# Two of four page groups of a sampled sequence transposed by VectorE and scored by 32x32 tiles; convolution and bonus moved to GpSimd

## The chip, the cores and the metric

The kernel runs on one core of a Trainium2 chip. The metric is the time on the device in microseconds; smaller is better. Before the change it is 2939.01 us, the median of 3 runs (2934.83 to 2949.97). A difference of some 0.5% is about what runs of this kernel can tell from none. All numbers of the kernel are float32.

## What is computed

One inference step of a decoder of two layers. 1024 prompt tokens (8 tiles of 128) go through each layer together with 8 sampled sequences of 4 new tokens each, whose past of 8192 positions lies in a paged cache. A layer projects its input, runs three mixers side by side (latent attention, an RWKV-7 recurrence, a short convolution), projects back, and ends in a mixture of 32 experts. Cut to what the change touches:

```python
# sampled sequences: attention over the cache (128 latent + 32 rotary values a key)
def _mla_sample(q_lat, q_rope, ckv, kr, ckv_pages, kr_pages, page_table):
    ckv_past = ckv_pages[page_table].reshape(bd, -1, MLA_KV_RANK)
    kr_past = kr_pages[page_table].reshape(bd, -1, MLA_ROPE_DIM)
    s_past = (jnp.einsum('bqhc,bkc->bhqk', q_lat, ckv_past)
              + jnp.einsum('bqhr,bkr->bhqk', q_rope, kr_past)).astype(jnp.float32) * ATTN_SCALE
    ...
    pr = jax.nn.softmax(jnp.concatenate([s_past, s_new], -1), -1).astype(ckv.dtype)
    return (jnp.einsum('bhqk,bkc->bqhc', pr[..., :n_past], ckv_past)
            + jnp.einsum('bhqk,bkc->bqhc', pr[..., n_past:], ckv))
# prompt tiles: the same over the prompt's own keys, causal, one block of 128 queries at a time
# recurrence: S <- S(diag(w) - kk^T (a*kk)) + v k^T, y = S r, then a group norm of y and
bonus = (jnp.sum(r * k * r_k, -1, keepdims=True) * v).reshape(b_, t_, RWKV_DIM)
out = (yn + bonus) * g
# convolution of width 3
padded = jnp.concatenate([buf0.astype(p.dtype), gate_c * u], 1)
y = conv_w[0] * padded[:, 0:t_]
for j in range(1, CONV_WIDTH):
    y = y + conv_w[j] * padded[:, j:j + t_]
return gate_b * y
```

## The kernel before

**Stages.** Per layer: a projection, the attention stage, the output projection with the router, and the experts. Only the attention stage changes in substance. It has a first slot, seven slots alike and a last one. In slot i four things run woven into one another: the recurrence of prompt tile i (`x`), the prompt attention of tile i-1 (`t`), what is left of tile i-1 (`w`), and the attention of sampled sequence i (`b`) over its 8192 cached keys. At the slot's end, the seam, tile i+1 (`y`) is begun.

**Order.** Every engine has its own program, and its order is written out by hand: functions `slot`, `end_of_slot`, `seam` and `first_slot` stand once for each engine (for TensorE at L1644, L1618, L1581, L1591; for VectorE `slot` at L3138 and `end_of_slot` at L3102; for ScalarE `end_of_slot` at L2315). Engines wait for one another on counters: `act_b.at(k, "k3")` is the count at which ScalarE has done step k3 of sequence k. Lists such as `PE_SATT`, `ACT_SATT`, `DVE_SATT` (from L185) repeat the order of steps so that the counts can be worked out ahead. An engine runs its instructions strictly in this order, so a wait holds up all that stands behind it.

**The two halves of a slot.** The front half is the prompt attention of tile i-1 over 2, 4, 6 or all 8 blocks of keys, woven with grams, squarings and inverses of the recurrence up to the product rr(2). The back half is `end_of_slot`: the rest of the recurrence in the order off1, off2, mv, off3, wt, u(0), st(0), u(1), st(1), and between these the sequence's scores and values.

**Scores of a sequence (TensorE, class Sample, L1505).** The 64 pages of 128 keys come in 4 groups g of 16 pages (`ckvr[g]`, loaded by GpSimd's indirect DMAs, keys in rows). `keys` (L1514) transposes 4 pages with a product with the identity; 16 such batches make a sequence, k0 to k15. ScalarE copies each batch from PSUM to `kT` (L2227). `scores` (L1526) works on half a group: for the first half it lays the rotary part of the whole group into PSUM with one 128x128 product against the block-diagonal rotary queries `qrbd` (`krT4[g % 2]` holds the rotary keys, transposed by VectorE in `ropes`, L2989), and then adds the latent part in four products of 32 output rows and 256 columns each. `both` (L1541) is two batches of `keys` and the `scores` of the half group before. An fp32 product is two passes of the array; the trace counts them as two instructions.

**After the scores.** VectorE takes the masked copy to `pS` with the maximum (`s`, L2997), joins the maxima of four row blocks (`max`, L3006), ScalarE takes the exponentials (`exp`, L2231), VectorE turns them in 32x32 blocks (`turned`, L3020), TensorE multiplies them with the pages (`v`, L1547), VectorE adds the result up (`o`). ScalarE's `p` (L2203) and VectorE's `s` (L2966) do the same for the prompt attention.

**VectorE's other work in the back half.** Copies of u, y and off1, the products kk of the next tile (L2639), rows of the next tile, rotary transposes 2 and 3, the convolution (`conv_first` L2901, `conv_rest` L2908), the bonus (`z`, L2939), and the state (`st`). GpSimd's main loop (L912) issues the page loads, powers for the norms, and the rotary loads 2 and 3 in `later_pages` (L850).

**Memory.** `grams` is a buffer of ten 512-column pieces for the recurrence's 64x64 grams of 4 heads, half of each piece in use; the convolution's temporaries lie in free halves.

## Time and profile before

| | before |
|---|---|
| median of the runs | 2939.01 us |
| span of the profiled execution | 2909.1 us |
| busy TensorE, VectorE, ScalarE, GpSimd | 2670.6, 1358.0, 799.2, 648.3 us |

The span runs from the first to the last instruction of the profiled execution; 29.9 us lie between it and the median of the runs. PE is TensorE's products, PEld its weight loads (beside the products), DVE is VectorE, ACT ScalarE, POOL GpSimd, SP the engine that issues most DMAs. Each layer's attention stage takes the parts of the span in which ScalarE and VectorE are busy five to seven tenths of the time; in between lie the projection, the output and the experts.

### The profile page before, as it was taken

The page shows a single profiled execution, that of the slowest core. Times are in us where ns is not written, and L with a number is a line of the kernel's source. Part 1 is how long each engine was busy: PE and PEld are TensorE (multiplying, and loading weights), DVE is VectorE, ACT ScalarE, POOL GpSimd, SP SyncE. Part 2 cuts the span into 40 slices and gives each one's busy share as a digit, 9 for nine tenths or more (in the row PEclk, how much of TensorE's full clock was granted, in tenths as well). Part 3 has the DMA queues.
Part 4 walks back from the last instruction along what each step waited for, and adds up shares of the span by engine and source line. Part 5 has one row for each costly group of instructions (what it writes and reads, how often), then busy time and mean ns, then how long its engine had stood idle before and what let it go on. Part 6 is the DMA issues. An engine that isn't in the chain of part 4 may idle for free.

```text
span 2909.1 us, 56004 instructions
## 1 busy us (share of the span) xinstructions
PE 2670.6 (92%) x22234; PEld 1459.2 (50%) x22234; DVE 1358.0 (47%) x3828; ACT 799.2 (27%) x1905; POOL 648.3 (22%) x664
## 2 busy tenths in 40 slices
PE   7999899999999959999599998999999997799996
PEld 4445666666655523333244456666666554233332
DVE  4313777666643552222451247677665536322224
ACT  0111455555532101111111014555555210011113
POOL 1000211111100045555320001111111000555543
PEclk9999999999999969999799998999999998899998
DMA  7112433332242549999661133334322326599985
GB/s 299 74 37 53 163 101 109 115 99 83 83 152 81 216 156 360 365 360 329 231 231 58 35 106 116 124 98 121 98 94 80 144 75 265 196 364 357 363 307 209
DMA packets 171814, 502.23 MB, mean 173 GB/s; under 512 B 48388, under 2 KB 89608, under 8 KB 146344
## 3 DMA queue, kind: packets, MB, share of 16 engines
q1 hardware_dynamic: 105624, 321.28, 32.1%
q0 software_dynamic: 50240, 120.23, 12.1%
q10 hardware_dynamic: 15696, 57.15, 4.9%
q8 instruction: 181, 2.97, 0.4%
q14 instruction: 73, 0.60, 0.1%
HBM read 629.15 MB, written 86.89 MB: 246 GB/s over the span
## 4 chain that ended last, share of the span: by engine, by line
PE 78%; DVE 10%; DMA 3%; ACT 3%; DVEq 2%; issue 2%; POOL 0%; POOLq 0%; SPq 0%; ACTq 0%
PE ps L964 70%; PE ps L961 8%; ACT PT L1924 1%; DVE S_all L2972 1%; DVE grams L2470 1%; DMA xd<-o_x 1%; DMA c_x<-xd 1%; ACT S_all L2206 1%; DVEq L2973 1%; DMA l_b<-ybd,dga 1%; DVE negm L2974 0%; DVE uu L2470 0%; DVE krT L2995 0%; DVE r_e L2470 0%; DVE t L2470 0%
## 5 line engine op out<-in xcount | busy, mean ns | idle before, releaser
L964 PE MATMUL ps<-w_slots,xbT 128*64 128x512 f32 (+1 forms) x2048 | 457.4, 599 | 19.0 <-DVE xbT L3429 19.0
L964 PE MATMUL ps<-hT,w_in 128*128 128x512 f32 x896 | 392.0, 595 | 1.2 <-ACT hT L1924 1.2
L867 POOL DMA_INDIRECT xb<-xd,idall x256 | 256.1, 1000 | 144.7 <-issue 80.4
L964 PEld LDWEIGHTS ps<-w_slots,xbT 128*64 128x64 f32 x2048 | 144.0, 138 | 286.7 <-issue 267.4
L964 PEld LDWEIGHTS ps<-hT,w_in 128*128 128x128 f32 x896 | 167.9, 190 | 203.3 <-issue 199.9
L3429 DVE STREAM_TRANSPOSE xbT<-xb 128x1024 f32<-128x1024 f32 x64 | 79.7, 1245 | 357.2 <-DMA xb<-xd,idall 355.0
L964 PE MATMUL ps<-w_out,o_mixT 128*128 128x512 f32 (+1 forms) x640 | 240.0, 555 | 1.4 <-DVE o_h L3235 1.3
L964 PE MATMUL ps<-w_slots,hidT 128*64 128x512 f32 (+1 forms) x1024 | 231.8, 593 | 4.7 <-ACT hidT L1924 2.6
L1924 ACT ACTIVATE kT<-ps 128x512 f32<-128x512 f32 x256 | 138.5, 593 | 128.0 <-PE ps L961 128.0
L964 PE MATMUL ps<-grams 64*64 64x64 f32 (+1 forms) x3536 | 143.1, 228 | 21.9 <-DVE grams L2470 20.0
L964 PE MATMUL ps<-kcat,qcat 96*128 96x512 f32 (+3 forms) x384 | 154.4, 511 | 8.4 <-DVE negm L2974 8.4
L961 PE MATMUL ps<-cst,S_all 128*128 128x128 f32 x832 | 137.7, 285 | 19.8 <-ACT PT L1924 15.7
L964 PEld LDWEIGHTS ps<-w_slots,hidT 128*64 128x64 f32 x1024 | 80.0, 137 | 145.6 <-issue 136.9
L799 POOL TENSOR_TENSOR lnt<-lnt,cst 128x1 f32<-128x1 f32 x36 | 37.3, 1036 | 517.3 <-DVE lnt L2479 517.3
L964 PEld LDWEIGHTS ps<-w_out,o_mixT 128*128 128x128 f32 (+1 forms) x640 | 97.9, 175 | 106.6 <-issue 101.4
L2530 DVE TENSOR_SCALAR stage<-ps,omu 128x512 f32<-128x512 f32 x32 | 24.0, 749 | 270.8 <-PE ps L964 270.8
L1924 ACT ACTIVATE PT<-ps 128x512 f32<-128x512 f32 (+3 forms) x208 | 102.2, 491 | 170.7 <-PE ps L961 132.4
L964 PEld LDWEIGHTS ps<-grams 64*64 64x64 f32 (+1 forms) x3536 | 123.3, 140 | 50.3 <-issue 37.8
L2972 DVE CUSTOM_DVE_ANT_0 S_all<-ps,window 128x256 f32<-128x256 f32 (+7 forms) x128 | 96.5, 754 | 104.9 <-PE ps L964 104.8
L2206 ACT ACTIVATE S_all<-S_all,negm 128x256 f32<-128x256 f32 (+7 forms) x128 | 98.9, 773 | 153.2 <-DVE negm L2974 153.0
L1924 ACT ACTIVATE yb<-ps 128x512 f32<-128x512 f32 x64 | 38.2, 597 | 367.7 <-DMA ybd<-yb 319.6
L961 PEld LDWEIGHTS ps<-cst,S_all 128*128 128x128 f32 x832 | 91.8, 141 | 72.7 <-ACT PT L1924 33.7
(439 smaller groups left out, 4088.4 us busy)
## 6 DMA issues: line engine op xcount, KB each, us to landing
w_slots<-in_w_gu SPq DMA_DIRECT2D x64, 2048.0 KB, 12.6
w_slots<-in_w_dn SPq DMA_DIRECT2D x64, 1024.0 KB, 6.8
ybd<-yb ACTq DMA_DIRECT2D x64, 512.0 KB, 8.3
pd<-stage SPq DMA_DIRECT2D x56, 256.0 KB, 2.5
w_in<-in_w_in SPq DMA_DIRECT2D x6, 2048.0 KB, 24.4
out_y<-c_h ACTq DMA_DIRECT2D x18, 512.0 KB, 2.8
o_mixT<-mixd SPq DMA_DIRECT2D x18, 512.0 KB, 3.7
xd<-o_x ACTq DMA_DIRECT2D x18, 512.0 KB, 2.8
```

Source lines behind the costliest of these rows:

```text
L799: return pool.tensor_tensor(x, x, mh.to_broadcast(shape), ALU.pow)
L867: pool.indirect_dma_start(xb[p % 2][:, 256 * q:256 * q + 256], None, x_quarters, bass.IndirectOffsetOnAxis(ap=idall[:, NE * q + p:NE * q + ...
L961: return pe.transpose(out, in_, ident[s, s])
L964: return pe.matmul(out, lhsT, rhs, start=start, stop=stop, skip_group_check=True)
L1924: return act.activation(out, in_, ACT.Copy)
L2206: self.done(act.activation(S_sb[h % 2][:, :keys], S_sb[h % 2][:, :keys], ACT.Exp, bias=negm[:, h:h + 1], scale=SCALE, accum_out=den[:, h:h ...
L2470: return dve.tensor_tensor(out, x, y, op)
L2530: dve.tensor_scalar(dst[:], src, omu[:, f:f + 1], None, ALU.mult)
L2972: dve.tensor_tensor_reduce(S_sb[h % 2][:, :keys], src, window[:, SEQ - keys:], 1.0, LOW, ALU.add, ALU.max, m8[:, h:h + 1])
L2973: dve.drain()
L3429: dve.transpose(xbT[p % 2][:].rearrange("p (c i t) -> p i c t", c=8, i=4), xb[p % 2][:].rearrange("p (i c t) -> p i c t", c=8, i=4)).then_ ...
```

## The change

- **Groups 0 and 1** of each sequence: VectorE transposes the keys in 32x32 blocks (`keys(g, part)`, four parts of 128x512 each) straight from `ckvr[g]` into `kTb`, in pieces laid into the front half of the slot. A block transpose leaves the latent's four quarters in different places, so TensorE scores with 32x32 tiles (`scores(g, part)`): 5 sets (four quarters of the latent and the rotary part) of 8 tiles with 256 columns, in two pieces (sets 0 and 1; 2, 3 and 4). The output of a group lies in two PSUM banks and its second half has its row blocks swapped, so `turned` takes three transposes for these groups.
- **Queries for this**: a new step `rep` copies the latent queries into four row strips (`qblk`), and the rotary queries are kept in four strips (`qrep`) in place of `qrbd`.
- **Groups 2 and 3** go the old way, with batches k0 to k7, singly or in pairs, into `kTb`; `late_scores(g, a_)` lays the rotary part with four 32x32 products of 512 columns in place of the one block-diagonal product.
- **TensorE's back half** is re-ordered, as are VectorE's and ScalarE's. The exponentials of group 2 move from the seam into the back half.
- **To GpSimd**: the prompt tiles' convolution (seven operations, between pages 3 and the rotary loads 2 and 3) and the bonus (two operations, ahead of the next first pages).
- **To ScalarE**: the copies u(0), u(1), y, one of off1's two, and kk (4 operations).
- **Maximum**: scores are multiplied by minus the scale in the masked copy and the minimum is taken, so the separate scaling (L2974) goes, and the combined maxima are copied where they were scaled.
- **Grams**: masks of a gram in one operation in place of two; pieces of 256 columns; `w_out` is loaded in another order, after the scores that still use its place.

In the diff, cut to its core, `end_of_slot` stands three times: for TensorE, ScalarE and VectorE, in this order.

```diff
-PE_SATT = "k0 k1 k2 k3 k4 k5 s0 k6 k7 k8 k9 s1 v0 k10 k11 k12 k13 s2 v1 k14 k15 s3 v2 v3".split()
-ACT_SATT = "k0 k1 k2 k3 k4 k5 k6 k7 e0 k8 k9 k10 k11 e1 k12 k13 k14 k15 e2 e3".split()
-DVE_SATT = "r0 r1 s0 m0 T0 r2 s1 m1 r3 o0 T1 s2 m2 o1 T2 s3 m3 o2 T3 o3".split()
+PE_SATT = "s0 k0 s1 v0 k1 k2 k3 v1 s2 k4 k5 k6 k7 s3 v2 v3".split()
+ACT_SATT = "k0 e0 k1 k2 e1 k3 k4 k5 e2 k6 k7 e3".split()
+DVE_SATT = "s0 m0 T0 s1 m1 r2 o0 T1 s2 m2 r3 o1 T2 s3 m3 o2 T3 o3".split()
+DVE_ATT = "1s0 1s1 1s2 1s3 1s4 1s5 1s6 2K0 1s7 1rden 1a 2r0 2K1 2r1".split()
+DVE_SATT0 = "r0 K0 r1 K1".split()
...
+            def conv(l, i):
+
+                def pf(col):
+                    return vec[:, col:col + 2].unsqueeze(2).to_broadcast([P, 2, P])
+                k, n = ("a", l, i), l * TILES + i + 1
+                pool.wait_ge(cv_in, 16 * (l * NPT + i + 1))
+                pool.tensor_tensor(cvp, cvp, cvx[:, 2:4], ALU.mult)
+                pool.drain()
+                pool.tensor_tensor(cvy, cvp[:, :, 0:P], pf(V_CW), ALU.mult)
+                for j in (1, 2):
+                    pool.tensor_tensor(cvt, cvp[:, :, j:j + P], pf(V_CW + 2 * j), ALU.mult)
+                    pool.drain()
+                    pool.tensor_tensor(cvy, cvy, cvt, ALU.add)
+                    pool.drain()
+                pool.wait_ge(mixC_out, 16 * n)
+                pool.tensor_tensor(mixC[:, 2:4], cvy, cvx[:, 0:2, LEAD:], ALU.mult).then_inc(pool_a.sem, pool_a.mark(k, "conv"))
+
+            def bonus(l, i):
+
+                k = ("a", l, i)
+                pool.wait_ge(act_a.sem, act_a.at(k, "mv"))
+                pool.tensor_tensor(mix[:].rearrange("p (h v) -> p h v", h=RH), tokm[:, 0:2, :].rearrange("p f (a v) -> p (f a) v", a=2), bc(bon[:], [P, RH, 64]), ALU.mult)
+                pool.drain()
+                pool.tensor_tensor(mix[:], mix[:], rows[:, R_LXB:R_LXB + 256], ALU.add).then_inc(pool_a.sem, pool_a.mark(k, "z"))
...
+                def rep(self):
+
+                    pe.wait_ge(dve_m.sem, dve_m.at(("proj", self.l), "F1.7"))
+                    pe.wait_ge(dve_a.sem, dve_a.at(self.k, "new"))
+                    for c in range(4):
+                        for j in range(4):
+                            m = mm(Q[c // 2][32 * j:32 * j + 32, 256 * (c % 2):256 * (c % 2) + 256], ident[:, 32 * c:32 * c + 32], qcurs[:], True, True)
+                    self.done(m, "rep")
...
+                def scores(self, g, part):
+
+                    if part == 0:
+                        pe.wait_ge(dve_b.sem, dve_b.at(self.k, f"K{g}"))
+                        if g:
+                            pe.wait_ge(dve_b.sem, dve_b.at(self.k, f"s{g - 1}"))
+                        elif self.b:
+                            pe.wait_ge(act_b.sem, act_b.at(("att", self.l, self.b - 1), "R"))
+                        else:
+                            pe.wait_ge(dve_a.sem, dve_a.at(("a", self.l, NPT), "st0"))
+                    else:
+                        pe.wait_ge(dve_b.sem, dve_b.at(self.k, f"r{g}"))
+                    keys = kTb[(g + 1) % 2].rearrange("p (a v c r) -> p a c v r", a=2, v=8, c=4)
+                    for c in ((0, 1), (2, 3, 4))[part]:
+                        for j in range(4):
+                            for a_ in range(2):
+                                i = (j + 2 * a_) % 4
+                                s, out = slice(32 * j, 32 * j + 32), Q[a_][32 * i:32 * i + 32, 0:256]
+                                if c < 4:
+                                    m = mm(out, qblk[s, c, self.b, :], keys[s, a_, c], c == 0, False)
+                                else:
+                                    m = mm(out, qrep[s, self.b, :], krT4[g % 2][s, 256 * a_:256 * a_ + 256], False, True)
+                    if part:
+                        self.done(m, f"s{g}")
...
+                def late_scores(self, g, a_):
+
+                    if a_ == 0:
+                        pe.wait_ge(dve_b.sem, dve_b.at(self.k, f"r{g}"))
+                        pe.wait_ge(dve_b.sem, dve_b.at(self.k, f"s{g - 1}"))
+                        for j in range(4):
+                            s = slice(32 * j, 32 * j + 32)
+                            mm(Q[0][s], qrep[s, self.b, :], krT4[g % 2][s], True, False)
...
             def end_of_slot(x, y, b, sample=None):
-                b.both(0)
+                b.scores(0, 0)
                 x.off1()
                 if sample:
                     sample.mixT()
-                b.both(1)
+                b.scores(0, 1)
                 x.off2()
-                b.both(2)
+                b.keys(0)
+                b.scores(1, 0)
                 x.mv()
                 x.off3()
-                b.both(3)
+                b.scores(1, 1)
                 x.wt()
-                b.both(4)
+                b.v(0)
+                b.keys(1)
                 x.u(0)
-                b.v(0)
-                b.both(5)
+                b.keys(2)
+                b.late_scores(2, 0)
                 x.st(0)
-                b.both(6)
+                b.keys(3)
+                b.v(1)
+                b.late_scores(2, 1)
                 x.u(1)
-                b.v(1)
-                b.both(7)
+                b.keys(4)
+                b.keys(5)
+                b.late_scores(3, 0)
                 x.st(1)
-                b.scores(7)
+                b.keys(6)
+                b.keys(7)
+                b.late_scores(3, 1)
                 seam(y, b)
...
             def end_of_slot(x, y, b, sample=None):
-                b.keys(0)
-                b.keys(1)
                 x.off1()
                 if sample:
                     sample.mixT()
                 y.th()
                 y.ssq()
+                x.off2()
+                b.keys(0)
+                x.mv()
+                b.exp(0)
+                x.wt()
+                b.keys(1)
+                x.u(0)
                 b.keys(2)
+                b.exp(1)
                 b.keys(3)
-                x.off2()
+                y.kk()
+                x.u(1)
                 b.keys(4)
                 b.keys(5)
-                x.mv()
+                b.exp(2)
                 b.keys(6)
                 b.keys(7)
-                b.exp(0)
-                x.wt()
-                b.keys(8)
-                b.keys(9)
-                b.keys(10)
-                b.keys(11)
-                b.exp(1)
-                b.keys(12)
-                b.keys(13)
-                b.keys(14)
-                b.keys(15)
+                x.y()
                 seam(y, b)
...
+                def keys(self, g, *parts):
+
+                    if 0 in parts:
+                        dve.wait_ge(ckv_in[g], 16 * (self.l * NB + self.b + 1))
+                        if self.b:
+                            dve.wait_ge(pe_b.sem, pe_b.at(("satt", self.l, self.b - 1), f"s{g + 2}"))
+                    for part in parts:
+                        s = slice(512 * part, 512 * part + 512)
+                        m = dve.transpose(kTb[(g + 1) % 2][:, s], flat(ckvr[g])[:, s])
+                    if 3 in parts:
+                        m.then_inc(dve_b.sem, dve_b.mark(self.k, f"K{g}"))
+
...
             def end_of_slot(x, y, b):
                 x.off1()
+                b.s(0)
                 x.off2()
+                b.max(0)
                 y.sg()
                 y.ssx()
-                y.kk()
-                b.s(0)
-                b.max(0)
                 x.off3()
-                x.z()
                 b.turned(0)
+                b.s(1)
+                b.max(1)
                 y.rows()
                 b.ropes(2)
-                x.conv_first()
-                b.s(1)
-                b.max(1)
-                x.u(0)
-                b.ropes(3)
                 b.o(0)
+                x.st(0)
                 b.turned(1)
-                x.st(0)
-                x.conv_rest()
                 b.s(2)
                 b.max(2)
-                x.u(1)
+                b.ropes(3)
                 b.o(1)
                 b.turned(2)
                 x.st(1)
                 b.s(3)
-                if x.i + 1 < NPT:
-                    x.y()
                 b.max(3)
-                if x.i + 1 == NPT:
-                    x.y()
                 seam(y, b)
 
             def slot(w, x, y, t, b):
@@ -3144,24 +3245,32 @@
                 x.kk2()
                 x.rkv_begun()
                 t.s(3)
+                b.keys(0, 0)
                 x.rkv_ended()
                 t.s(4)
                 w.hnx()
+                b.keys(0, 1)
                 x.gramD()
                 t.s(5)
+                b.keys(0, 2)
                 x.gram23()
                 x.sq(0)
                 t.s(6)
+                b.keys(0, 3)
                 x.gram4()
                 w.yn()
                 x.rr(0)
                 t.s(7)
+                b.keys(1, 0)
                 x.sq(1)
+                b.keys(1, 1)
                 x.rr(1)
                 t.rden()
+                b.keys(1, 2)
                 t.a()
                 b.ropes(0)
                 x.rr(2)
+                b.keys(1, 3)
                 b.ropes(1)
                 end_of_slot(x, y, b)
```

## Rows read from the trace of the kernel before

**Rows 1.** The page: busy times by engine, and the chain that ended last.

```profile
PE 2670.6 (92%) x22234; PEld 1459.2 (50%) x22234; DVE 1358.0 (47%) x3828; ACT 799.2 (27%) x1905; POOL 648.3 (22%) x664
...
PE 78%; DVE 10%; DMA 3%; ACT 3%; DVEq 2%; issue 2%; POOL 0%; POOLq 0%; SPq 0%; ACTq 0%
```

**Rows 2.** Windows: stretch, length, busy us (count) by engine, PEclk, DMA share, GB/s.

```profile
core 0 of [0], span 2909.1 us
...
1855.30:1881.00 25.70, 22.25 (x352) 15.86 (x348) 18.97 (x71) 13.94 (x39) 2.02 (x2) 1.00 0.20 45
2009.70:2045.00 35.30, 34.59 (x562) 24.69 (x558) 24.98 (x91) 19.08 (x52) 8.54 (x9) 1.00 0.50 165
...
2117.40:2158.30 40.90, 36.27 (x464) 25.80 (x460) 23.78 (x71) 21.86 (x47) 2.02 (x2) 1.00 0.14 34
```

**Rows 3.** TensorE's timeline, second layer's slot 4: start us, us, operation, [idle before].

```profile
2009.72 1.09 PE L961 MATMUL ps<-cst,ckvr 128*128 128x128 f32 x8
2011.52 0.68 PE L964 MATMUL ps<-cst,grams 64*64 64x64 f32 x16 [0.71 <-DVE grams L2470]
...
2014.00 1.02 PE L964 MATMUL ps<-krT,qrbd 128*128 128x512 f32 x2
2014.95 0.64 PE L964 MATMUL ps<-kT,qcurs 128*32 128x256 f32 x8
2015.52 1.15 PE L964 MATMUL ps<-grams 64*64 64x64 f32 x32
2016.60 1.09 PE L961 MATMUL ps<-cst,ckvr 128*128 128x128 f32 x8
2017.62 0.64 PE L964 MATMUL ps<-kT,qcurs 128*32 128x256 f32 x8
...
2037.71 0.37 PE L964 MATMUL ps<-th,wlora 64*128 64x128 f32 x1
```

**Rows 4.** The same view, gram products on four 64x64 tiles.

```profile
2135.05 0.46 PE L964 MATMUL ps<-l,ta 64*64 64x64 f32 x16
2135.33 0.41 PE L964 MATMUL ps<-ta,l 64*64 64x64 f32 x16
```

**Rows 5.** Timeline of VectorE in the same back half.

```profile
2018.44 0.69 DVE L3003 CUSTOM_DVE_ANT_0 PT<-ps,window 128x512 f32<-128x512 f32 x1 [0.26 <-PE ps L964]
...
2020.84 0.42 DVE L2470 TENSOR_TENSOR grams<-grams,ps 128x256 f32<-128x256 f32 x1
...
2022.54 0.20 DVE L3027 STREAM_TRANSPOSE pnT<-pn 32x32 f32<-32x32 f32 x1 [0.44 <-ACT pn L2238]
...
2023.27 0.31 DVE L2470 TENSOR_TENSOR tmpr<-rowt,cs 128x32 f32<-128x32 f32 x3
...
2024.35 0.70 DVE L2995 STREAM_TRANSPOSE krT<-krr 128x512 f32<-128x512 f32 x1
2024.98 0.39 DVE L2470 TENSOR_TENSOR grams<-cvx 128x260 f32<-128x260 f32 x1
...
2030.98 0.29 DVE L2470 TENSOR_TENSOR ST<-ST,e_p 128x128 f32<-128x128 f32 x1
```

**Rows 6.** Timeline of ScalarE in the same back half.

```profile
2020.44 1.08 ACT L1924 ACTIVATE kT<-ps 128x512 f32<-128x512 f32 x2 [0.74 <-PE ps L961]
```

**Rows 7.** Groups by shape, whole run: busy us, mean ns of one | idle

```profile
L2995 DVE STREAM_TRANSPOSE krT<-krr 128x512 f32<-128x512 f32 x64 | 44.5, 696 | 0.0
...
L799 POOL TENSOR_TENSOR gn<-gn,cst 128x4 f32<-128x4 f32 x32 | 32.7, 1023 | 372.8 <-DVE gn L2937 327.5 <-DVE gn L2665 45.3
...
L2974 DVE TENSOR_SCALAR negm<-m 128x1 f32<-128x1 f32 x128 | 19.6, 153 | 10.2 <-issue 0.4
```

**Rows 8.** Timeline of VectorE, first slot of the second layer.

```profile
1758.30 0.42 DVE L2470 TENSOR_TENSOR grams<-grams,ps 128x256 f32<-128x256 f32 x1 [1.18 <-PE ps L964]
```

**Rows 9.** Timeline of GpSimd in slot 4, second layer.

```profile
2006.81 1.02 POOL L826 DMA_INDIRECT S_all<-in_cache_ckv,pidx  x1 [11.37 <-PE ps L961]
```

**Rows 10.** DMA issues, 800 to 870 us: count, median us to landing.

```profile
krr<-in_cache_kr,pidx POOLq DMA_INDIRECT x2, 4.9
```

247 lines of the change are left out of this document (137 added, 110 removed).

## The prediction

> **What bounds the kernel now.** I read the page's busy times and chain first [rows 1]: TensorE is busy 92% of the span and holds 78% of the chain that ended last. A mean over stages hides what the change meets, so I cut the attention stage into its slots with busy times by stretch [rows 2]. A slot has two halves. The back half (recurrence of the tile, scores of the sample) lasts 35.3 us in slots 1 to 6 of either layer, with TensorE busy 34.6: it is bound by TensorE outright, and its only idle piece is 0.7 us at the start, for an operation of VectorE on the grams (at 2011.52, [rows 3]). VectorE is busy 25.0 us there. The front half (prompt attention of the tile before, with the new tile's recurrence) lasts 25.7 us when the prompt attention covers 2 key blocks and 40.9 with 6; TensorE idles 3.5 to 4.6 us in it (length less busy). VectorE is busy 19.0 of 25.7 us in the short one and 23.8 of 40.9 in the long one. So TensorE work taken out of the back half pays until VectorE's chain binds; VectorE work put into the front half costs little where it is long and more where it is short.
>
> **What leaves TensorE.** [Rows 3] give the distance from start to start at full clock: eight 128x128 transposes 1.02 us, the rotary product with the block matrix 0.95, four column-tiled score products (8 instructions of 256 columns) 0.57. A group of 16 pages is two times eight transposes, one rotary product and two score pieces: 2.04 + 0.95 + 1.14 = 4.1 us, four groups 16.5 us of the 28.0 between the start of the half (2009.72) and the first product of the seam (2037.71).
>
> **What takes its place in groups 0 and 1.** 40 products on 32x32 tiles, 80 instructions of 256 columns: for each quarter of the latent, and for the rotary part, eight tile positions, each with two passes. A pass of 512 columns takes about 0.43 us (half of the pair at 0.95, less a change of mode), so 256 columns take 0.21. If all eight positions run side by side, a set costs 2 x 0.21 = 0.43 us. The nearest rows say they do: in the gram products, four positions of 64x64 (two row halves, two column halves), 16 instructions of 64 columns start 0.28 us before the next batch [rows 4]. That is 0.07 us for four, near one pass of 64 columns. The four column tiles of the old scores share all rows and still take 0.57 for 2 x 0.21. The group is cut in two pieces of 2 and 3 sets; with 0.14 for each change of mode (0.57 - 0.43) they cost 1.0 and 1.4 us, 2.4 a group instead of 4.1. The other end is 4.5 a group, if the two positions on one row strip took turns.
>
> **Groups 2 and 3** keep 16 transposes, now singly or in pairs: a single batch of four is 0.6 us (half of 1.02 less 0.14, plus 0.14), a pair 1.02. Their rotary product becomes four 32x32 tiles of 512 columns, two passes side by side: 0.86 + 0.14 = 1.0, no gain. Group 2: 4 x 0.6 + 1.0 + 1.14 = 4.5; group 3: 2.04 + 1.0 + 1.14 = 4.2. All four: 13.5 us instead of 16.5 (with the pieces in their places I get 2.8 us of work saved). Over 16 slots: 45 us, if nothing else came late.
>
> **What comes late instead.** VectorE and ScalarE are walked in the new hand-written order, with the old durations [rows 5, 6]: mask-and-minimum of a group with its combination 2.4 us (2018.44 to 2020.84), exponentials 1.1 (two key copies begin on ScalarE at 2020.44 and take 1.0, the turning starts at 2022.54), turning 0.7, rows of the next tile 1.1, rotary transposition 0.63. From the end of the recurrence's last product in the front half (time 0): off1 can't start before 1.8, as now; off2 ends at 5.8, the value products at 8.3, the scores of group 1 at 10.3. ScalarE does the mv copy first and the exponentials of group 0 after it, to 10.4; VectorE turns them (three instructions now, 1.2 us, for the halves are swapped) to 11.6, takes group 1's scores and maxima to 14.0, the rows to 15.1, rotary keys 2 to 15.7. TensorE reaches late_scores(2, 0) at 15.1 and waits **0.6**. Then st(0) to 18.2. VectorE needs two state operations of 0.3 each [rows 5] and turns group 1 to 19.4; TensorE, at 18.7, waits **0.7** for v(1). Scores 2 end at 21.0; VectorE's maxima and then rotary keys 3, which the new order puts behind max(2), end at 24.2; TensorE has only u(1) and two batches of transposes, to 22.6, and waits **1.5**. Last, late_scores(3, 1) stands right behind keys(7), whose copy on ScalarE takes 0.54 (two in 1.08, [rows 6]) and its hand-over: **0.8** more, where st(1) stood between them before. Work 28.0 - 2.8 = 25.2 and waits 3.6: 28.9 instead of 28.0. After that the seam (7.3 us to 2045.00) is as before. So a back half gets 0.9 us longer, 16 of them +14 us: TensorE's work is gone, but VectorE's chain is now the longer one. Each link is good to 0.2 us or so, the sum to about 1 us a slot, 16 us in all.
>
> **Cover.** Convolution (six operations at about 0.42 us, one 0.39), bonus, kk, u and y copies, one gram copy leave VectorE: about 6 us of 25. They lie between waits, not on the chain just walked, except that conv stood before ropes and s. ScalarE takes kk (4 operations), u, y and the gram copy, and loses 8 key copies; it is busy 19 of 35 us.
>
> **VectorE in the front half.** 8 transposes of 128x512 at 0.63 net (mean 696 ns, [rows 7]) are 5.0 us. The new form of the maximum drops 8 scalings (153 ns each, [rows 7], with the drain about 0.2): 1.6. Merged gram masks save 0.5. In the short fronts VectorE works nearly without a break up to the last gram: four parts inserted before it (2.5) less 1.9 make +0.6 us; later parts fit into its waits. In the long fronts (17 us of VectorE idle) the inserts are covered and the scalings shorten the chain: -0.7. For 3 short and 3 long fronts a layer and the last slot (-1): -1.3. In the first slot VectorE's chain alone sets the pace; its gap of 1.2 us before a gram addition [rows 8] and a few like it cover only part of 2.5 us of transposes before rr(0) and 2.5 before rr(2): +2.5 a layer. The new step rep (32 instructions and two copies, before the sample's u) +2. Sum of these: about +3 a layer, +6.
>
> **GpSimd** gets seven operations of 256 elements before the rotary loads 2 and 3, and two before the next first pages. Its queue: pages 3 (issued 2.9 us before time 0, [rows 9]), conv, ropes 2, ropes 3, the row root, bonus, pages of the next slot. The trace has no such operation on it: a 4-column power takes 1.0 us [rows 7], VectorE takes 0.42 for the same shape. At 1.0 each conv ends near 5, rotary keys land about 5 after their issue [rows 10], wanted at 15: no cost. It costs from about 1.6 us each on. The Trainium skill, "GPSIMD Engine Reference", section "Performance versus the Vector engine", gives some 2.6 cycles per element for two inputs, which would be an estimated 0.6 us plus dispatch: no cost either.
>
> **Sum.** The median of the runs is 2939.0, the profiled span 2909.1 (first line of [rows 2]); 29.9 lie around it, and I leave them. 2939 + 14 + 6 = **2959 us**. W_out's loads are reordered behind the last scores; the products of the first output tile reach them later than they land (0 to 4 us, taken as 0).
>
> **Rivals.** (A) The forecast: VectorE's chain takes the place of the transposes, 2945 to 2980; chance 0.45. (B) The other side, faster: the waits in the back half don't appear, because VectorE and ScalarE, freed of 6 us and 8 copies, run ahead of my walk; TensorE keeps its 2.8 us a slot: 2939 - 45 + 6 = 2900. It decides in late_scores(3, 0): once rotary keys 3 are ready less than 0.7 us after keys(5), more than half is kept, about 2920. Against it: the order puts them behind max(2). Chance 0.2. (C) Gain and waits cancel, 2930 to 2950: 0.17. (D) GpSimd is slow or blocks VectorE's operations, rotary keys or the row root late by 1.5 to 3 us a slot: 2985 to 3005. Chance 0.12. (E) Tiles on one row strip, or in one bank, take turns: 2.1 us more for each early group, 67 us more: 3026, or 3160 by the bank rule. Chance 0.06.
>
> **How the numbers follow.** 0.5% is 14.7 us, about what a measurement tells from no change. Faster by more: most of B, 0.18. Within: C, the lower third of A, a little of B, 0.34. Slower: the rest of A, D and E, 0.48. The range leaves out E, the upper end of D and the best of B: 2916 to 3004. A's own range is 2945 to 2980.
>
> **What would show it.** In the new trace: back halves of 36 us rather than 32.5; in the list of waits TensorE held by VectorE's rotary transposes (krT) and by ScalarE's copies of the key transposes, about 1.5 and 0.8 us a slot; score batches of 80 instructions in 2.4 us (4.5 under E); GpSimd's products under 1.2 us; VectorE in the short fronts busy 22 us. It is wrong if the back half falls below 34 us, or if the fronts move by more than 1.5 us each.

## The result and the profile after the change

| | before | after |
|---|---|---|
| median of the runs, us | 2936.92 (4 runs, 2929.07 to 2949.97) | 2973.80 (4 runs, 2966.41 to 2983.94) |
| ratio to before, 95% interval | | 1.0132 [1.0109, 1.0156] |
| span of the profiled execution, us | 2909.1 | 2970.2 |

The change makes the kernel 1.3% slower, 36.9 us by the medians. The predicted time was 2959. The profiled execution of after took 2972.2 us, 2.0 more than its own span. So the 29.9 us that the prediction called time around the span were mostly a difference between executions: the one profiled before was a short one. The difference of the two spans, 61.1 us, therefore overstates the change.

The page of after, busy times and chain, answers to [rows 1]:

```profile
PE 2661.4 (90%) x23962; PEld 1440.1 (48%) x23962; DVE 1345.3 (45%) x3546; ACT 775.1 (26%) x1901; POOL 744.7 (25%) x808
...
PE 74%; DVE 11%; issue 4%; ACT 3%; another core or an unknown queue 3%; DMA 2%; DVEq 2%; POOL 1%; POOLq 0%; ACTq 0%; SPq 0%
```

TensorE is busy 9 us less although it has 1728 instructions more, and its part of the chain falls from 78% to 74%. VectorE's grows by one point only, "issue" by two: time in which an engine waited for nothing that the profile shows.

To see where the time went I cut both spans into stages. Windows of before, in the columns of [rows 2]: attention of layer 1 and 2 (from the first product with `w_in` to the first with `w_out`), then experts of layer 1 and 2:

```profile
43.21:843.64 800.43, 759.48 (x8514) 480.61 (x8513) 441.82 (x1463) 306.50 (x771) 92.72 (x94) 0.98 0.31 96
1475.43:2272.01 796.58, 754.33 (x8514) 477.57 (x8512) 451.24 (x1471) 309.14 (x774) 95.12 (x96) 0.99 0.31 98
1061.20:1475.43 414.23, 378.57 (x1697) 138.31 (x1697) 115.74 (x168) 51.19 (x108) 211.51 (x207) 0.95 0.89 323
2492.54:2909.10 416.56, 387.62 (x1680) 133.64 (x1680) 117.00 (x153) 62.43 (x133) 213.79 (x222) 0.98 0.86 313
```

The same four windows of after, then slot 4 of layer 2, back half with seam, and the short and the long front half that answer to [rows 2]:

```profile
43.80:866.55 822.75, 749.63 (x9379) 467.06 (x9377) 436.12 (x1331) 294.30 (x769) 140.25 (x166) 0.98 0.31 96
1505.95:2327.32 821.37, 747.62 (x9378) 466.68 (x9376) 446.83 (x1339) 297.13 (x772) 142.45 (x168) 0.98 0.31 97
1083.33:1505.95 422.62, 382.60 (x1696) 142.47 (x1697) 115.74 (x168) 51.24 (x108) 212.16 (x207) 0.94 0.87 317
2544.38:2970.20 425.82, 392.04 (x1680) 134.82 (x1680) 117.13 (x153) 62.49 (x133) 214.63 (x222) 0.96 0.85 306
2056.95:2094.99 38.04, 33.28 (x661) 23.09 (x661) 21.38 (x81) 17.41 (x51) 13.71 (x17) 1.00 0.46 151
1895.09:1921.24 26.15, 22.10 (x352) 15.97 (x349) 21.66 (x65) 14.08 (x39) 2.77 (x3) 1.00 0.20 47
2169.49:2209.99 40.50, 36.28 (x464) 25.82 (x461) 26.43 (x65) 22.06 (x47) 2.78 (x3) 1.00 0.15 36
```

The attention takes 47.1 us more (1597.0 to 1644.1). The experts' 17.6 us more are hardly the change's: their code is the same, and over the 14 profiles of this case their stage takes 414 to 429 us. The 414.2 and 416.6 of before are the shortest of either layer, one more sign that its profiled execution was a short one. The medians differ by only 36.9 us; the 10 us between that and the attention's 47.1 are not placed, as there is one profile of each kernel. In the attention TensorE is busy 16.6 us less and its stage is 47 us longer, so 64 us of idle time are new. They lie mostly in the back halves. With its seam one takes 38.0 us instead of 35.3 with TensorE busy 33.3 instead of 34.6. The fronts, 26.2 and 40.5 instead of 25.7 and 40.9, hardly move.

Summed over the 14 back halves that end in a seam (slots 0 to 6 of both layers, the first slot being 0; the seam is 7.29 us in both; the distances are between starts of TensorE's products, my own evaluation of the traces):

```
part                                          before    after    difference, us
from off1 to the seam, 14 halves              367.1     408.2    +41.1
from the half's first product to off1          23.7      22.3     -1.4
front halves, 14                              433.1     436.1     +3.0
projection to first lora product, slot 0, 2   497.9     501.8     +3.9
from slot 6's seam to w_out, 2                173.1     173.7     +0.6
```

The front half of slot 0 counts here from 7.29 us after the slot's first product with `wlora`. The last line holds slot 7: its two fronts are 3.0 us shorter in sum, its two back halves with what follows 3.7 longer (own evaluation).

TensorE's timeline of the half at 2056.95 shows what a half consists of now (start us, us, operation, [idle before]; it answers to [rows 3]):

```profile
2058.51 0.68 PE L1011 MATMUL ps<-cst,grams 64*64 64x64 f32 x16 [0.46 <-DVE grams L2582]
...
2060.06 1.09 PE L1011 MATMUL ps<-grams,qblk 32*32 32x256 f32 x32
2060.95 0.64 PE L1011 MATMUL ps<-krT,grams 32*32 32x256 f32 x16
2061.51 1.15 PE L1011 MATMUL ps<-grams 64*64 64x64 f32 x32
...
2065.14 0.94 PE L1011 MATMUL ps<-grams 64*64 64x64 f32 x15
2066.49 0.26 PE L1011 MATMUL ps<-grams 64*64 64x64 f32 x1 [0.41 <-issue]
2066.67 1.47 PE L1011 MATMUL ps<-kTb,qblk 32*32 32x256 f32 x27
...
2074.35 1.06 PE L1011 MATMUL ps<-krT,grams 32*32 32x512 f32 x8 [0.63 <-DVE krT L3083]
2075.34 0.64 PE L1011 MATMUL ps<-grams,qcurs 128*32 128x256 f32 x8
...
2078.37 1.08 PE L1011 MATMUL ps<-ckvr,PT 128*32 128x128 f32 x32 [0.97 <-DVE PT L3139]
...
2082.90 1.06 PE L1011 MATMUL ps<-krT,grams 32*32 32x512 f32 x8 [1.38 <-DVE krT L3083]
...
2087.14 0.64 PE L1011 MATMUL ps<-kTb,qcurs 128*32 128x256 f32 x8 [0.74 <-ACT kTb L2010]
```

The four waits that were forecast stand at their four places: 0.63, 0.97, 1.38 and 0.74 us. The second piece of a group (48 instructions) takes 0.89 + 0.56 = 1.45 us from 2060.06 to 2061.51. What was not forecast stands at 2066.49: a pause that has no releaser, "issue". Between 2065.14 and 2070.29, where the values of group 0 begin, lie 5.15 us, for work that takes 3.43 us in the undisturbed halves.

The list of TensorE's waits, 1825 to 2250 us of after (engine, line, released by: us in total, times, longest):

```profile
PE ps L1011 <- DVE krT L3083: 10.0, 10, 1.4
PE ps L1011 <- DVE PT L3139: 7.0, 6, 2.0
PE ps L1011 <- ACT kTb L2010: 4.4, 6, 0.7
...
PE ps L1011 <- issue: 1.2, 3, 0.4
```

`krT` is the rotary transposition, `PT` the turned exponentials, `kTb` the key copies: none of the three is in the list of before over the same slots (1790 to 2200 us). The pauses without a releaser are largely missing from this list (1.2 us): most of them fall between weight loads, and the products' modelled ends cover them. They are seen by the distances between starts.

GpSimd in the same half (start us, us, operation, [idle before]):

```profile
2053.80 1.02 POOL L870 DMA_INDIRECT S_all<-in_cache_ckv,pidx  x1 [11.68 <-PE ps L1008]
2054.85 0.75 POOL L848 TENSOR_TENSOR cvx<-cvx 128x260 f32<-128x260 f32 x1
2059.87 0.61 POOL L850 TENSOR_TENSOR cvx<-cvx,vec 128x256 f32<-128x256 f32 x1 [4.27 <-issue]
...
2063.63 0.64 POOL L857 TENSOR_TENSOR mixC<-cvx 128x256 f32<-128x256 f32 x1
2064.42 1.00 POOL L874 DMA_INDIRECT krr<-in_cache_kr,pidx  x1
2065.72 0.96 POOL L874 DMA_INDIRECT krr<-in_cache_kr,pidx  x1 [0.30 <-issue]
```

The products take 0.61 to 0.75 us. But the drain behind the first of them stands 4.3 us, behind the page load issued just ahead. So the convolution ends at 2064.27, 7.5 us after the last product of the front half (about 2056.8), and both rotary loads are issued at 2064.42 and 2065.72, exactly beside TensorE's pause.

### The profile page after: what moved, and what is told of

Its sections match the earlier page's. It is cut to its first block, busy times and chain, and to the rows that moved or that the text cites. A ratio compares the mean times of both kernels' runs of the same rounds, so it can differ in the third digit from the quotient of the medians.

```text
span 2970.2 us, 59162 instructions
## 1 busy us (share of the span) xinstructions
PE 2661.4 (90%) x23962; PEld 1440.1 (48%) x23962; DVE 1345.3 (45%) x3546; ACT 775.1 (26%) x1901; POOL 744.7 (25%) x808
## 4 chain that ended last, share of the span: by engine, by line
PE 74%; DVE 11%; issue 4%; ACT 3%; another core or an unknown queue 3%; DMA 2%; DVEq 2%; POOL 1%; POOLq 0%; ACTq 0%; SPq 0%
PE ps L1011 69%; PE ps L1008 5%; DVE S_all L3061 1%; ACT PT L2010 1%; DVE krT L3083 1%; DMA xd<-o_x 1%; DVE grams L2582 1%; DVE grams L3093 1%; DVE PT L3139 1%; ACT kTb L2010 1%; DMA l_b<-ybd,dga 0%; DVE PT L3108 0%; DMA c_x<-xd 0%; DVE t L2582 0%
## 5 line engine op out<-in xcount | busy, mean ns | idle before, releaser
L2318 ACT ACTIVATE S_all<-S_all,low 128x256 f32<-128x256 f32 (+7 forms) x128 | 98.9, 773 | 137.1 <-DVE low L3061 136.8
L818 POOL TENSOR_TENSOR gn<-gn,cst 128x4 f32<-128x4 f32 (+1 forms) x36 | 36.9, 1024 | 388.3 <-DVE gn L3024 339.3
L2010 ACT ACTIVATE grams<-ps 128x256 f32<-128x256 f32 (+2 forms) x170 | 75.7, 455 | 207.8 <-PE ps L1011 141.8
```

The source lines that it names most:

```text
L818: return pool.tensor_tensor(x, x, mh.to_broadcast(shape), ALU.pow)
L2010: return act.activation(out, in_, ACT.Copy)
L2318: self.done(act.activation(S_sb[h % 2][:, :keys], S_sb[h % 2][:, :keys], ACT.Exp, bias=low[:, h:h + 1], scale=-1.0, accum_out=den[:, h:h + ...
```

## Experiments

Where the mean halves are compared they go by the table below. Each kernel has one profiled execution, so single events weigh in it: one half of e1_r3 and one of e5_order take 32.8 and 32.1 us, where their others take 27.1 to 28.1 and 25.2 to 27.5. It has the mean distance between the starts of TensorE's products over the same 14 halves, cut at the places where the waits stand, and the attention of both layers (own evaluation; `gap` is the stretch of off3, scores(1, 1) and wt, the last part is the one from late_scores(3, 0) to the seam, and steps that stay at their value in nearly all kernels are left out; before had 26.22 us from off1 to the seam and 1597.0 in the attention):

```
              gap   v(0) to  before  before  v(1) to before   last    off1 to   attention,
                    u(0)     ls20    v(1)    u(1)    ls30     part    the seam  both layers
after         4.69  2.83    1.05    1.90    2.27   2.44      4.81    29.16     1644.1
e1_r3         4.76  2.84    1.16    1.80    2.16   1.02      5.00    28.05     1622.6
e2_st1        4.82  2.88    1.11    1.84    2.17   2.46      4.00    28.36     1630.2
e3_few        4.78  2.77    1.00    1.84    2.17   2.46      4.81    28.76     1637.0
e4_pool       3.46  2.77    0.94    1.63    2.05   2.48      4.81    28.39     1628.1
e5_order      4.80  2.79    0.86    1.77    2.21   1.02      4.19    26.98     1609.9
e6_late       4.79  2.83    1.01    1.67    2.06   2.48      4.81    28.75     1637.0
e7_all        4.85  2.83    0.59    1.73    2.12   1.02      4.24    26.51     1594.1
e8_third      4.78  2.77    0.93    1.66    2.06   2.48      4.81    28.73     1640.0
e9_nokr       3.43  2.77    0.99    1.65    2.05   2.48      4.81    27.27     1610.9
e10_queue     3.43  2.77    2.46    1.61    2.85   2.33      4.97    30.85     1668.8
e11_best      3.43  2.77    0.59    0.96    2.76   1.02      4.03    25.47     1593.4
e12_exp       4.63  2.94    0.60    0.60    2.12   1.02      4.23    25.29     1580.7
```

ls20 and ls30 are late_scores(2, 0) and (3, 0); a "before" column holds the transposes ahead of that step and the wait. Without a wait, ls20 needs 0.59, v(1) 0.59 and ls30 1.02.

**The wait for rotary keys 3.** The order of VectorE is undone at one place:

```diff
                 b.s(2)
-                b.max(2)
                 b.ropes(3)
+                b.max(2)
                 b.o(1)
```

> The changed kernel with one step moved on VectorE: rotary transposition 3 stands before the joining of group 2's maxima, not behind it. Theory (order): TensorE's wait of 1.46 us before late_scores(3, 0) is there only because of that place; it goes in all 16 back halves, and the exponentials of group 2, 0.7 us later, have room until the seam: 23 us less, about 2950. Rival (no slack): what comes off there comes back at the values of group 2 or at the last scores: less than 8 us gained. Rival (landing): the rotary keys 3 themselves arrive late, so the wait stays at 1.4 us.

Measured: 2941.87 us, ratio to before 1.0039 [1.0022, 1.0056]. The stretch ahead of late_scores(3, 0) falls from 2.44 to 1.02 us in all 14 halves. The list of waits over the same stretch, 1825 to 2250 us of this kernel:

```profile
PE ps L1011 <- DVE PT L3139: 6.9, 6, 1.5
...
PE ps L1011 <- DVE krT L3083: 1.7, 3, 0.9
```

The wait for `krT` falls from 10.0 to 1.7 us, and `PT` stays. This term of the sum was a real cost, the largest of the four waits, and one line of order away from going. It is the condition under which rival B would have kept more than half of its gain; that gain did not come with it (2942 us, and B had said about 2920).

**st(1) as cover.** TensorE's st(1) goes back between the last transposes and the scores that wait for ScalarE's copy of them:

```diff
                 b.late_scores(3, 0)
-                x.st(1)
                 b.keys(6)
                 b.keys(7)
+                x.st(1)
                 b.late_scores(3, 1)
```

> The changed kernel with st(1) on TensorE moved behind keys(7), where it covers ScalarE's copy. Theory (cover): the wait of 0.81 us before late_scores(3, 1) goes: 13 us less over 16 halves, about 2961. Rival: st(1), 1.0 us later, delays ScalarE's copy of y and VectorE's state update, and the wait reappears in the seam or the next front half: no change.

Measured: 2947.35 us, 1.0053 [1.0028, 1.0079]. The last part of the half falls from 4.81 to 4.00 us, by the 0.8 that the walk had as its fourth wait. The attention is 13.9 us shorter, as expected; the ratio fell by more (1.0132 to 1.0053, some 23 us), and the rest is not placed.

**Is it the number of short instructions?** The pause in off3 comes behind the 32 short instructions of scores(1, 0). Here the first pieces of groups 0 and 1 are two products of 128x128 tiles, 4 instructions instead of 32:

```diff
+                    if part == 0:
+                        for a_ in range(2):
+                            mm(Q[a_][:, 0:256], qblk[:, 0, 0:4, :], keys[:, a_, 0], True, False)
+                        return
-                    for c in ((0, 1), (2, 3, 4))[part]:
+                    for c in (2, 3, 4):
```

> The changed kernel with the first piece of the scores of groups 0 and 1 as two products of 128x128 and 256 columns, 4 product instructions of about the same total time in place of 32 on small tiles; the scores of these groups are then not the reference's (three of five sets are right). Everything else is as it was. Theory (instruction supply): the gaps of 0.7 us each, 1.3 us a half, that appear in the middle of off3, of scores(1, 1) or of wt at instructions that wait for nothing come from the density of TensorE's instructions in this stretch; with 128 fewer instructions (weights and products) a half they go, and the stretch from off3 to the end of wt takes 3.4 us as in the slots without a gap, not 4.7. Rival (a neighbour): the gaps come from data or from another engine's traffic, and the stretch keeps 4.7.

Measured: 2951.20 us in a single run; the scores of these groups are left incomplete. The stretch with the pause stays at 4.78 us, so the density of instructions ahead of it is not what makes it. A miss that narrowed the search.

**Is it GpSimd's new work?** One clearing stands for the convolution's arithmetic, and one for the bonus's, so neither is computed:

```diff
-                pool.tensor_tensor(cvp, cvp, cvx[:, 2:4], ALU.mult)
-                pool.drain()
...
+                pool.memset(mixC[:, 2:4], 0.0).then_inc(pool_a.sem, pool_a.mark(k, "conv"))
```

> The changed kernel with GpSimd's seven operations of the convolution and two of the bonus replaced by one clearing each, so neither is computed. Theory (GpSimd costs nothing): the back halves keep 30.8 us on average, total within 5 us of the changed kernel. Rival (contention): VectorE's state update in slots 1 to 3, which starts 1.0 us late beside GpSimd's rotary issue, comes in time, since GpSimd's queue is emptied 5 us sooner: the waits before the values of group 1 fall from 1.3 us to 1.0 on average and the two clock dips of slot 3 vanish, 5 to 15 us less. The gaps in the stretch off3 to wt stay at 1.3 us in both.

Measured: 2946.42 us in a single run. The pause leaves off3 (3.46 us), but 0.8 us appear earlier, between off1 and mv (6.64 instead of 5.74). In this kernel the rotary loads 2 and 3 are issued some 6 us earlier; the pause has moved along with them. The longer stretches before v(1), 1.8 to 2.7 us in six of the 14 halves of after, are gone too: all are 1.63.

**All the orders together.** The two edits above, and ropes(2) ahead of the next tile's rows, turned(1) ahead of st(0):

```diff
-                y.rows()
                 b.ropes(2)
+                y.rows()
                 b.o(0)
-                x.st(0)
                 b.turned(1)
+                x.st(0)
```

> The changed kernel with all four hand-written orders mended: VectorE's rotary transposition 2 ahead of the rows, the turning of group 1 ahead of st(0), rotary transposition 3 ahead of group 2's joining, and TensorE's st(1) behind keys(7). Theory (order): the four waits of a back half (0.46, 1.31, 1.44 and 0.81 us on average, 4.0 in all) go, except what VectorE's chain still holds; the gaps of 1.3 us near off3 stay. 16 halves: 50 to 64 us less than the changed kernel, 2910 to 2920 beside a kernel before of 2931: faster than before. Rival (VectorE's chain binds): two of the waits were one and the same chain, so that only the 1.44 and 0.81 that were taken off singly go: about 35 us less, 2935.

Measured: 2927.15 us, 0.9966 [0.9944, 0.9989], between the 2910 to 2920 of the theory and the 2935 of its rival. The waits before late_scores(2, 0), late_scores(3, 0) and (3, 1) shrink, that before v(1) stays at 1.77. The turning's place in VectorE's order is not what it hangs on; the exponentials of ScalarE, which the turning waits for, are left (the last kernel moves them).

**Is it the convolution's load?** `load_conv` on SyncE fetches 768 rows of 520 bytes when GpSimd has finished the convolution of the tile before, which is now just before the pause. It is made to wait until late in the half:

```diff
                 if i:
                     sp.wait_ge(pool_a.sem, pool_a.at(("a", l, i - 1), "conv"))
+                    sp.wait_ge(pe_b.sem, pe_b.at(("satt", l, i - 1), "s2"))
```

> The changed kernel with the load of the next tile's convolution rows (768 rows of 520 B, issued by SyncE) held back until the scores of group 2 are done, where it stood before the change. In every back half of four kernels the gaps begin within half a microsecond of that load's first packet, and where the convolution was left out they moved with it by 5 us. Theory (this load): the stretch off3 to wt falls to 3.4 us in all slots, 1.3 us a half: 20 us less, about 2950. Rival (GpSimd): the gaps belong to GpSimd's rotary loads 2 and 3, which are issued at the same point of its queue and stay: the stretch keeps 4.7 and the time stays at 2970.

Measured: 2963.52 us, 1.0092 [1.0069, 1.0116]. The stretch stays at 4.79 us: the load is not its cause. The 7 us that this run gains in the attention come mostly at v(1) (1.67 and 2.06 instead of 1.90 and 2.27). With the orders as well:

> The four orders and the late load together. Theory: gains add, 50 to 64 and 20 us: 2890 to 2900, a back half of 26 us from its start to the seam instead of 28.0 before the change. Rival: TensorE now runs ahead of VectorE, whose work in the back half becomes the bound and gives waits at the values of groups 1 and 2: 2905 to 2920.

Measured: 2923.57 us, 0.9971 [0.9954, 0.9989]. That is no better than the orders alone (0.9966), and above what theory and rival had said. The attention of the profiled execution is 15.8 us shorter than in e5_order, some 6 of them in the one long half of that kernel; the medians show no gain. And with a third of the load (256 rows) left at its old place and the rest moved behind s2:

> The changed kernel with the convolution rows in two loads: 256 of the 768 rows at the changed kernel's place, 512 held back until the scores of group 2. If the gap goes with the number of rows it falls from 1.3 us to about 0.4 a half; if it goes with the load as such it stays at 1.3; if the load has nothing to do with it, 1.3 too, but then the late load of all rows doesn't remove it either.

Measured: 2967.35 us in a single run, stretch 4.78 us. The size of the load has no effect on the pause either.

**Is it the issue of the rotary loads?** The loads 2 and 3 are left out, and groups 2 and 3 use the rotary keys of groups 0 and 1:

```diff
-                pool.wait_ge(dve_b.sem, dve_b.at(k, "r0"))
-                ropes(l, b, 2)
-                pool.wait_ge(dve_b.sem, dve_b.at(k, "r1"))
-                ropes(l, b, 3)
```

> The changed kernel without GpSimd's rotary loads 2 and 3 (groups 2 and 3 take the rotary keys of groups 0 and 1, so these scores are not the reference's). In seven kernels the gaps in TensorE's stream begin 0.08 and 0.85 us after the start of the second of these issues (rotary loads 2 and 3), wherever it stands. Theory (issue): TensorE gets its instructions slowly while GpSimd issues these indirect loads, and short products show it; without the issues the stretch off3 to wt takes 3.4 us in every half and nothing appears elsewhere: 1.3 us a half, 21 us less. Rival (convolution or bonus on GpSimd, or the convolution load): these stay as they are, and so would the gap, 4.7 us.

Measured: 2937.38 us in a single run beside 2936.01 for before. The stretch is 3.43 us in every one of the 14 halves. TensorE's timeline in slot 4 of layer 2 of this kernel (columns as above):

```profile
2040.63 0.68 PE L1007 MATMUL ps<-grams 64*64 64x64 f32 x16
2041.24 1.09 PE L1007 MATMUL ps<-kTb,qblk 32*32 32x256 f32 x32
2042.13 0.64 PE L1007 MATMUL ps<-krT,grams 32*32 32x256 f32 x16
...
2044.06 1.08 PE L1007 MATMUL ps<-ckvr,PT 128*32 128x128 f32 x32
```

From off3 to the values it is 3.43 us, where after had 5.15, and the batches of 16 and 32 are whole. A search of all traces for pauses of 0.55 us and more between two weight loads of 64 or 32 rows that wait for nothing gives the same picture (own evaluation, attention stages only):

```
kernel      such pauses   where they begin
before          0         -
after          23         0.07 to 0.14 or 0.77 to 0.90 us after the start of an issue of krr
e6_late        27         the same (26 of them)
e9_nokr         0         -
e4_pool        17         0.65 to 0.68 after it (14 of them)
e10_queue      14         0.65 to 0.70 after it
e11_best       14         0.66 to 0.68 after it
e7_all         27         as in after (26 of them)
```

A pause is about 0.7 us long, and where two follow one another some 15 instructions lie between them. In the kernels where both loads are issued ahead of off3 (e4, e10, e11) a half has one pause, in the others up to two. Packets of the queues that load instructions have no such fixed distance: the last one comes 0.5 to 3.8 us before a pause in after.

Nearly all these places have in common a second issue, 1.3 or 1.5 us behind a first: so it is for 22 of the 23 pauses of after and for all 14 of e10 and of e11. An issue with none close ahead of it shows a pause in one half each of after, e6 and four other kernels, and mostly nothing. 14 page loads of e9_nokr start beside 32 weight loads of 64 rows that keep their pace, none more than 0.053 us behind the one before. The first rotary load of a half in before does the same (2011.43 in slot 4 of layer 2, 31 weight loads). There is also a place where a second issue shows none: in slot 0 of before (324.72, layer 1) 24 weight loads of 64 rows keep their pace beside it, from 0.29 us after its start; TensorE had just waited 0.9 us.

**Issuing the rotary loads first.** GpSimd's queue becomes pages 3, ropes 2, ropes 3, row root, convolution, bonus:

```diff
                 pages(l, b, 3)
-                conv(l, b)
...
                         row_root(l, i + 1)
+                    conv(l, i)
                     bonus(l, i)
```

> The changed kernel with GpSimd's queue re-ordered: rotary loads 2 and 3 and the row root first, then convolution and bonus. The drain behind an indirect load, 4.3 us in the middle of the convolution, then holds nobody, and the rotary loads are issued where they were before the change. Theory (issue): the gap moves 6 us forward, into scores(0, 1), and is 0.8 us as where the convolution was left out; the stretch off3 to wt falls to 3.4; VectorE's late state update in slots 1 to 3 goes with the issue that stood beside it: in all 0.8 us a half, 13 us less, 2960 beside 2937 before. Rival: the convolution, now late, holds back the page loads of the next slot behind it, and front halves grow by more than 1 us.

Measured: 2996.89 us, 1.0202 [1.0174, 1.0230], the slowest of all. The pause left off3 as expected and is 0.8 us, but the stretch ahead of late_scores(2, 0) grew from 1.05 to 2.46 us. Why, VectorE and GpSimd show together. First VectorE, slot 5 of layer 1 of this kernel (rows of the next tile, then the rotary transposition that TensorE waits for):

```profile
690.75 0.85 DVE L2582 TENSOR_TENSOR tmpr<-rowt,cs 128x32 f32<-128x32 f32 x3
691.67 0.54 DVE L2582 TENSOR_TENSOR rowt<-tmpr 128x32 f32<-128x32 f32 x1
692.13 0.81 DVE L2769 SCALAR_TENSOR_TENSOR rowt<-rowt,ss,rows 128x192 f32<-128x192 f32 x1
692.87 0.88 DVE L2770 SCALAR_TENSOR_TENSOR rowt<-rowt,ss,rows 128x128 f32<-128x128 f32 x1
693.67 0.70 DVE L3083 STREAM_TRANSPOSE krT<-krr 128x512 f32<-128x512 f32 x1
```

GpSimd at the same time:

```profile
690.69 0.69 POOL L854 TENSOR_TENSOR cvx<-cvx,grams 128x256 f32<-128x256 f32 x1
691.52 0.64 POOL L857 TENSOR_TENSOR mixC<-cvx 128x256 f32<-128x256 f32 x1
692.12 0.61 POOL L863 TENSOR_TENSOR mix<-tokm,bon 128x256 f32<-128x256 f32 x1
692.88 0.72 POOL L865 TENSOR_TENSOR mix<-mix,rows 128x256 f32<-128x256 f32 x1
```

And the same operations of VectorE in after, slot 4 of layer 2, where GpSimd works on nothing of the kind:

```profile
2072.45 0.36 DVE L2582 TENSOR_TENSOR tmpr<-rowt,cs 128x32 f32<-128x32 f32 x3
2072.89 0.19 DVE L2582 TENSOR_TENSOR rowt<-tmpr 128x32 f32<-128x32 f32 x1
2073.00 0.41 DVE L2769 SCALAR_TENSOR_TENSOR rowt<-rowt,ss,rows 128x192 f32<-128x192 f32 x1
2073.33 0.34 DVE L2770 SCALAR_TENSOR_TENSOR rowt<-rowt,ss,rows 128x128 f32<-128x128 f32 x1
```

Beside GpSimd the rows take 2.9 us (690.75 to 693.67), alone 1.1 (2072.45 to 2073.59), and VectorE's starts at 692.13 and 692.87 are GpSimd's to 0.01 us. In these rows VectorE moves on to its next operation of two inputs in SBUF when GpSimd changes to its next product. The Trainium skill, "SBUF — State Buffer", section "Who interferes with whom", says that a VectorE instruction with two SBUF inputs contends with a GpSimd instruction that reads SBUF, and calls this contention an exclusive lock in which the order of issue decides who is blocked. This trace agrees: 0.54 instead of 0.19 us, 0.88 instead of 0.34. After this wait v(1) often runs at a lower granted clock: 0.50 to 0.65 in 8 of the 14 halves (2.85 instead of 2.05 us on average over all 14). It need not: in 4 of the 11 halves with a wait of 2.1 us the clock stays at 1.00.

**A version out of both.** The orders and the new queue, and ScalarE's exp(1) ahead of keys(1):

> All four orders, GpSimd's queue re-ordered, and ScalarE's exponentials of group 1 ahead of its copies of k1, u(0) and k2, behind which they ended 1.2 us late for the values of group 1 once TensorE's other waits were gone. Theory: against the four orders alone (0.9966 of before) 1.2 us a half for the exponentials and 0.5 for the queue: 27 us less, ratio 0.987, about 2900 beside 2937; a back half of 25.0 us from off1 to the seam. Rival (VectorE is full): the chain over VectorE's maxima holds the values of group 1 anyway, and only the queue's 8 us come: ratio 0.994.

Measured: 2919.05 us, 0.9949 [0.9929, 0.9969], the ratio of the rival and not the 0.987 of the theory. The back half falls to 25.47 us, but v(1) to u(1) takes 2.76 us. It is as long as in e10 and for another reason: here the granted clock is 1.00. TensorE's and GpSimd's rows in slot 4 of layer 2 of this kernel:

```profile
2042.51 1.52 PE L1011 MATMUL ps<-ckvr,PT 128*32 128x128 f32 x32 [0.24 <-issue]
...
2040.77 1.01 POOL L870 DMA_INDIRECT ckvr<-in_cache_ckv,pidx  x1 [0.17 <-issue]
2042.09 0.97 POOL L874 DMA_INDIRECT krr<-in_cache_kr,pidx  x1 [0.30 <-issue]
```

The new queue brings a page load and a rotary load, 1.3 us apart, to v(1). In 12 of the 14 halves such a pair stands there and the stretch takes 2.46 to 2.97 us instead of 2.05; in one a pair stands there and it takes 2.05, and the one without a pair takes 2.06. In e7_all one half has the pair at this place, and it alone takes 2.90. So the loss is not bound to rotary loads 2 and 3, nor to products of 32 and 64 rows: v(1) has 128 rows and 32 columns. The 14 fronts, with the seams ahead of them, take 444.7 us in sum instead of 436.1. Of these 8.6 us 5.6 lie in a single seam (slot 0 of layer 2, 12.94 instead of 7.29 us at a granted clock of 0.74); the rest was not tried by itself. So the last kernel keeps the queue of the change and takes the orders, the later load of the convolution, and one move on ScalarE:

```diff
                 b.keys(1)
-                x.u(0)
-                b.keys(2)
                 b.exp(1)
+                x.u(0)
+                b.keys(2)
                 b.keys(3)
```

> The four orders and the late convolution load (measured at 0.9971 of before), GpSimd's queue as in the changed kernel, and ScalarE's exponentials of group 1 behind its copy of k1 and ahead of u(0) and k2. In the four-orders kernels TensorE still waits 1.1 us on average before the values of group 1, because these exponentials stand behind the copy of k2 and end 3 us after the maxima are ready. Theory (ScalarE's order): that wait goes, 1.1 us a half, 18 us: ratio 0.991, and the front halves stay as they were, since the queue of GpSimd, which lengthened them by 0.6 us each in the last kernel, is left alone. Rival: VectorE's turning of group 1, which must also have rows and o(0) behind it, holds the values as before: ratio 0.997.

Measured: 2903.61 us, 0.9908 [0.9889, 0.9928], faster than before and than after. Its windows of the two attention stages (columns of [rows 2]):

```profile
43.51:834.80 791.29, 746.31 (x9378) 465.78 (x9376) 433.84 (x1331) 294.86 (x769) 139.72 (x166) 0.98 0.32 99
1470.25:2259.65 789.40, 744.52 (x9379) 464.68 (x9377) 444.83 (x1339) 297.57 (x772) 142.22 (x168) 0.99 0.32 101
```

TensorE is busy as long as in after (745 and 748 us a layer) and the stage is 32 us shorter. The stretch ahead of v(1) is 0.60 us: no wait is left there. The pause in off3 still is (4.63 us).

## Why the prediction was right or wrong

The likeliest case, A (2945 to 2980, VectorE's chain takes the transposes' place), holds the measured 2974, and its four waits are all there. But 2959 came out 15 us low: one step of the prediction failed, and one term was mis-sized.

**The step that failed: the convolution and the rotary loads on GpSimd at no cost.** The prediction asked only whether the rotary keys land in time. They do. What it did not ask is what the two issues stand beside once the convolution has moved them from the start of the half to off3. Experiments e4, e9 and e10 show that TensorE loses time where those loads are issued, one close behind the other, beside short products, be it by the issue or by what it sets going: 4.69 - 3.43 = 1.26 us a half in after, 17.6 us in the 14 halves. With 0.4 x 14 = 5.6 us more of waits that is more than the 14.8 us by which the median missed. It is not more than the profiles show: their attention stages differ by 47.1 us where 20 were forecast. In before the first of the two loads is issued beside products of 64 rows and the second runs on into transposes of 128 rows, and nothing is to be seen at either. Within this step two parts held or missed on their own. GpSimd's products take 0.61 to 0.75 us, under the bound of 1.2; the prediction's estimate of 0.6 us plus dispatch, from the Trainium skill, "GPSIMD Engine Reference", section "Performance versus the Vector engine", agrees with that. "Ends near 5" was 7.5, because of 4.3 us in a drain behind the page load.

**New scores.** Predicted 1.0 and 1.4 us for the two pieces; measured 1.02 (2063.18 to 2064.20) and 1.45. All eight 32x32 positions run side by side with four row tiles in each of two banks, so rival E falls: taking turns would have cost 1.7 us a set, and five sets take 2.47. By the rule of the Trainium skill, "TensorEngine Tiling (Array Packing)", section "Restrictions and Gotchas", different row tiles cannot access the same PSUM bank at the same time; in its time this trace does not agree.

**Late groups.** The rotary part as four tiles: predicted 1.0, measured 0.99 (2074.35 to 2075.34). The work of a half without the four waits and the pauses is 25.0 us by the table's undisturbed values, predicted 25.2.

**The waits.** Means over the 14 halves: 0.46 ahead of late_scores(2, 0) (predicted 0.6), 1.31 ahead of v(1) (0.7; in slot 4 itself 0.97), 1.42 (1.5) and 0.81 (0.8), 4.0 in all instead of 3.6. The walk was good to 0.2 us except at v(1), where it took one slot for all. In six halves, all in slots 0 to 3, the stretch ahead of v(1) is longer, and in slot 3 VectorE's addition to the state comes about 1 us late: it starts 1.20 us after TensorE's `uu,grams` in slot 3 of layer 2 (2006.46 and 2005.26) and 0.21 in slot 4 (2076.40 and 2076.19), and an issue of GpSimd covers the first (2005.69 to 2006.64). The two longest waits there, of about 2 us, are followed by a lower clock. The window of after in which that wait ends, slot 3 of layer 2:

```profile
2007.50:2011.00 3.50, 2.57 (x40) 1.78 (x40) 0.86 (x2) 1.55 (x5) 0.33 (x1) 0.63 0.68 277
```

The granted clock is 0.63 in it, that is 1.2 GHz in most of it, after a wait of 1.96 us, and v(1) to u(1) takes 3.63 instead of 2.05 us. It happens in two of the 14 halves, 0.2 us in the mean. The trace shows these two things together; that the issue delays VectorE's addition is not shown by itself, though e6, e8, e4 and e9, which move or take away what stands around it, are without the long waits.

**Back half.** Predicted +0.9 us; measured 39.7 / 14 = +2.8 (the first two lines of the sum above). Of the 1.9 by which the forecast fell short, 1.3 are the pause, 0.4 the waits, 0.2 the clock.

**Fronts and first slot.** Three terms, a layer each. `rep` was put at +2: its 32 instructions take 1.86 us (289.57 to 291.43 in layer 1), and the line that holds them grew by 1.9. The first slot was put at +2.5 for VectorE's transposes: the rest of slot 0, up to its back half, grew by 0.8 us in layer 1 and shrank by 0.6 in layer 2, so by 0.1; this term is the one that was mis-sized. The other fronts and the last slot were put at -1.3: the fronts of slots 1 to 6 grew by 1.4, that of slot 7 shrank by 1.5. In sum +3.9 for both layers where +6 was forecast. The 1.4 is not clear of chance: over the profiles of all kernels the fronts of slots 1 and 2 take 24.3 to 28.1 us, now one value and now another. With the 14 back halves (+39.7) and the two of slot 7 (+3.7, with what follows) this gives the 47.1, but for rounding. VectorE is busy 2.7 us more in the short and in the long front, and TensorE feels next to nothing of it.

**Rivals.** B said that VectorE and ScalarE would run ahead of the walk; they didn't, but its point of decision was the right one: with rotary keys 3 ready in time (e1) the loss shrinks to 0.4%, though B had it at no loss. D named GpSimd as the place, at 1.5 to 3 us a slot, by slow operations or by blocked ones of VectorE. The operations are not slow, and in after they block little, since VectorE works on PSUM or on one input while they run (its `s` and `max` of group 0, 2060 to 2064.8); in e10, with the same work 6 us later, the blocking is there in full. C is excluded by the interval. The expected gain of 45 us was real in the sense that TensorE has 2.8 us less to do a half. e12 collects part of it: 16.3 us in the attention against before.

**The experts** were taken at zero, and nothing on record speaks against it; that they vary by 14 us between profiles is one reason why the sum of the two spans could not be compared with the prediction.

What stays open: why TensorE's instructions come slowly beside an indirect issue. The runs show that it goes and comes with two indirect loads issued 1.3 or 1.5 us apart, and that it begins 0.1 to 0.9 us after the start of an issue, nearly always the second; they don't separate the issue from what it sets going. Nor was it tried to issue the two loads further apart.

## What to carry to other kernels

When work moves to another engine's queue, list everything queued behind it there, and for each of these not only whether it is still in time but also what runs beside it at its new moment. When a bound engine is relieved, walk the next engine's order link by link and move what is awaited (here a transposition of 0.7 us, the exponentials) ahead of what nobody waits for yet. Four such moves were worth more than the whole change. To judge a change of one stage, compare that stage in the two profiles: the experts, with the same code in all kernels, differed by up to 14 us from one execution to the next.

## What the hardware showed unexpectedly

- While GpSimd issued the second of two indirect loads 1.3 or 1.5 us apart (in a few halves the first too), TensorE got about 15 instructions in 0.77 us in streams of 32- and 64-row products, with pauses of 0.7 us, though it waited for nothing; products of 128 rows and 32 columns lost 0.4 to 0.9 us in e11. Streams of 128-row transposes at the same moment (17 instructions in 0.93 us in before, own evaluation) show no change. The Trainium skill, "SBUF — State Buffer", section "Who interferes with whom", says "PE and ACT never wait on anyone"; that is said of SBUF's ports, and these pauses need not be such a wait, but TensorE is not untouched by GpSimd here.
- A drain on GpSimd behind one short product took 4.3 us when an indirect load had been issued just before (2054.85 + 0.75 to 2059.87).
- VectorE's operations with two inputs in SBUF took 2 to 3 times as long beside GpSimd's products of 256 elements (0.88 instead of 0.34 us), in step with them.
- Eight 32x32 tile positions over two PSUM banks ran side by side at 256 columns: 32 instructions in 0.89 to 1.02 us.
